# Input weights scaled chunk by chunk, and a first tile projected in f32, in a one-core DeltaNet and sliding-window layer

### Which function is being tuned?

```python
h    = rmsnorm(x, pre_norm_w)
proj = h @ w_in                       # 1024 x 3336
(qa, ka, va, za, ba, aa, qb, kb, vb, zb) = split(proj)
qkv  = silu(causal_depthwise_conv(concat(qa, ka, va), conv_w))    # 4 taps
o_a  = rmsnorm(gated_deltanet(qkv, aa, ba), dn_out_norm_w) * silu(za)   # 4 heads x 128, chunks of 64
o_b  = sliding_window_sink_attention(rope(qb), rope(kb), vb, sinks) * silu(zb)   # 8 query, 2 kv heads x 64
out  = x + rmsnorm(concat(o_a, o_b) @ w_out, post_norm_w)         # w_out 1024 x 1024
```

### Which lines change?

Constants are issued by ScalarE's queue and the sinks as one DMA of whole rows; x of tile 0 is SyncE's first DMA, and `rows` moves to `y_out`. Each chunk c of `w_in` gets a power of two of its own (`w_pow2[:, c]`, per row), from a sum of magnitudes on ScalarE over 1536 columns and a maximum on VectorE over 1800; its high and low halves follow in the same loop, the low one in four parts. The row scales are undone on the transposed x: `copy_xt` moves to ScalarE as 16 copies of 128x128 with a scale per partition (`x_factor`), in every tile. Tile 0 is projected in f32 from the raw chunks into seven banks of its own. The first 8 pieces of tile 1 run ahead of the rest of step 1, and the split of `w_out` moves from step 0 into step 1; its scale is made at the end of step 0.

```diff
@@ sync
-            sp.dma_start(rows[0:48, :], conv_w[0]...)        # and the eight other constants
-                    sp.dma_start(sinks8[:, 4 * half:4 * half + 4],
-                                 sw_sinks[:, half::2].broadcast_to([128, 4])).then_inc(const_loaded, 16)
+            sp.dma_start(x_in[:, :], x[0, 0:TOK, :]).then_inc(x_loaded, 16)
...
-                if c == 0:
-                    sp.wait_ge(cols_t, 1)
-                    sp.dma_start(x_in[:, :], x[0, 0:TOK, :]).then_inc(x_loaded, 16)
+            done(sp, xh_ready, 0)
+            sp.dma_start(x_in[:, :], x[0, TOK:2 * TOK, :]).then_inc(x_loaded, 16)
@@ tensor
+            def first_fills():
+                done(pe, xt_ready, 0)
+                pe.wait_ge(mask_link, 1)
+                for c in range(NC):
+                    pe.wait_ge(w_loaded[c], 64)
+                    for f in FIRST_ORDER:            # V, KVB, K, QB, ZA, ZB, Q
+                        if c == NC - 1 and f == FILL_ZB:
+                            done(pe, conv_in_ready[2], 0)
+                            done(pe, kv_raw_ready, 0)
+                            turn_x(1)
+                        dst = bank[FIRST_BANK[f]]
+                        if f in FILL_COL:
+                            for b in range(4):
+                                col = FILL_COL[f] + 128 * b
+                                last = mm(dst[:, 128 * b:128 * b + 128], w_raw[:, c + 1, col:col + 128], xt_first(c),
+                                          start=c + b == 0, stop=c == NC - 1 and b == 3)
+                        else:
+                            ...
+                            last = mm(dst[:, 0:n_col], xt_first(c), w_raw[:, c + 1, col:col + n_col], ...)
+                    if c < NC - 1:
+                        last.then_inc(w_used, 1)
...
+                if t == 1:
+                    pe.wait_ge(w_lo_ready, LOW_PARTS * NC)
+                    fill(EARLY, ahead=True)          # EARLY = 8
+                    gate_columns(0)
+                    done(pe, gate_b_ready, 0)
+                    for g in range(3):
+                        done(pe, conv_in_ready[g], 0)
@@ scalar
+            act.dma_start(...)                       # eight constants, sinks_raw among them
+            def copy_xt(n):
+                done(act, x_turned, n)
+                if n == 1:
+                    act.wait_ge(w_range_ready, 1)
+                else:
+                    done(act, fill_ready[FILL_Q], n - 1)
+                for s in range(2):
+                    src = bank[6 + s][:, :].bitcast(F16).rearrange("p (c n) -> p c n", c=NC)
+                    for c in range(NC):
+                        last = f(xt_half[:, s, c, :], src[:, c, :], ACT.Identity, scale=x_factor[:, c:c + 1])
+                last.then_inc(xt_ready, 1)
+            def first_step():
+                conv_fill(0, 0, FILL_V)              # its halo copy waits for w_range_ready
+                small_fill(0, 0); query_raw(0); tanh_gate(0, 0, FILL_ZA); copy_xt(1)
+                ...                                  # conv_tanh, conv_fill, w_out_sums(0..3)
+            for c in range(NC):
+                act.wait_ge(w_loaded[c], 64)
+                f(summed, w_raw[:, c + 1, 0:W_SUMMED], ACT.Abs, accum_out=w_sum[:, c:c + 1]).then_inc(sums_ready, 1)
+                if c:
+                    w_high(c - 1)                    # waits w_scale_ready, w_used, w_lo_ready
+            normalise(1)
+            w_high(NC - 1)
@@ vector
+            for c in range(NC):
+                dve.wait_ge(w_loaded[c], 64)
+                link(v.tensor_reduce(w_max[:, at], w_raw[:, c + 1, W_SUMMED:COLS], AX_X, ALU.max, ...))
+                w_low(c - 1, 0)
+                linked(); dve.wait_ge(sums_ready, c + 1)
+                link(v.scalar_tensor_tensor(w_sum[:, at], w_max[:, at], w_sum[:, at], norm_abs[:, at], ALU.max, ALU.mult))
+                w_low(c - 1, 1)
+                ...                                  # two more short operations, w_low parts 2 and 3
+                link(v.reciprocal(x_factor[:, at], w_pow2[:, at]))
+                linked()
+                v.scalar_tensor_tensor(row_scale[:, at], ...).then_inc(w_scale_ready, 1)
+            ...                                      # w_low(7, 0..3) between x_factor, rescale (w_range_ready), mix_f
@@ vector, step 0
+                    gate(0, 0, FILL_ZA)              # gates of tile 0 wait for fill_ready[FILL_Q]
+                    convolve(0, FILL_V, ...); silu(0, 2); convolve(0, FILL_K, ...); gate(0, 0, FILL_ZB)
+                    silu(0, 1); convolve(0, FILL_Q, range(4)); silu(0, 0)
+                    done(dve, g_col_t, 0)
+                    v.tensor_copy(g_cols[:, 0:4], bank[2][:, 0:4]).then_inc(g_cols_used, 1)
+                    w_out_scale()                    # waits for ScalarE's sums, GpSimd's all-reduce
+                    return
@@ vector, step 1: w_out_low(0) to w_out_low(7) at eight places, copy of slot 0 behind the last; copy_xt taken out
```

More of the change, by code:

```diff
@@ L173, in build, with xt_first, fill_bank, x_split @@
         near_dram = nc.dram_tensor("near_scratch", (128, 4 * BLOCK), F32, kind="Internal").ap()
-        rows = x_in[0:57, 0:128]
+        rows = y_out[0:57, 0:128]
+        x_half_1 = y_out[:, :].bitcast(F16).rearrange("p (s n) -> p s n", s=2)
+        x_first = shared
         cols = sb("cols", [128, 57])
         conv_taps = cols[:, 0:48]
-        small = sb("small", [128, 201])
+        small = sb("small", [128, 247])
+        def xt_first(c):
+            return (decay, mt)[c // 4][:, c % 4, :]
+        def fill_bank(t, f):
+            return bank[FIRST_BANK[f] if t == 0 else (t + f) % 2]
+        def x_split(n):
+            return x_half_1 if n == 1 else x_half
         def cut(at, n):
@@ L421, in step, with fill @@
                 queue = iter(PIECES)
[L423 removed]
+                asked = issued = 0
+                def fill(n, ahead=False):
+                    nonlocal asked, issued
                     if not proj:
                         return
[L427 removed]
+                    asked += 0 if ahead else n
+                    while issued < (n if ahead else asked):
+                        issued += 1
                         f, b = next(queue)
@@ L647, in step @@
                 project_out(range(0, 4), out_a_half, False, y_ready)
-            turn_x(0)
-            pe.wait_ge(w_lo_ready, 2 * NC)
+            done(pe, xh_ready, 0)
+            for c in range(NC):
+                last = nc.tensor.transpose(bank[6 + c // 4][:, 128 * (c % 4):128 * (c % 4) + 128],
+                                           x_first[:, 128 * c:128 * c + 128], ident)
+            last.then_inc(x_turned, 1)
             run_steps(pe, step)
@@ L773, in step @@
                     small_fill(t, p)
-                    if not mix:
-                        w_out_high(1)
+                    if first:
+                        w_out_high(4)
                 if mix:
@@ L789, in step @@
                 if proj:
-                    done(act, fill_ready[FILL_QB], t)
-                    if mix:
-                        done(act, pv_ready, m)
-                    f(shared[:, 0:512], bank[(p + FILL_QB) % 2][:, :], ACT.Identity, scale=unscale).then_inc(
-                        q_raw_ready, 1)
+                    query_raw(t)
+                    if first:
+                        w_out_high(6)
                 if mix:
@@ L1039, in step @@
                 gate_steps = gates(t) if proj else None
+                if not mix:
+                    gate(0, 0, FILL_ZA)
+                    convolve(0, FILL_V, [0, 1])
+                    next(gate_steps)
+                    convolve(0, FILL_V, [2, 3], between=gate_steps)
+                    silu(0, 2)
+                    convolve(0, FILL_K, [0, 1, 2], between=gate_steps)
+                    for _ in gate_steps:
+                        pass
+                    convolve(0, FILL_K, [3])
+                    gate(0, 0, FILL_ZB)
+                    silu(0, 1)
+                    convolve(0, FILL_Q, range(4))
+                    silu(0, 0)
+                    done(dve, g_col_t, 0)
+                    v.tensor_copy(g_cols[:, 0:4], bank[2][:, 0:4]).then_inc(g_cols_used, 1)
+                    w_out_scale()
+                    return
                 if mix:
@@ new lines, in _, with w_low @@
+            last.then_inc(xt_ready, 1)
+            def w_low(c, part):
+                if c < 0:
+                    return
+                dve.wait_ge(w_hi_ready, 2 * c + part // 2 + 1)
+                if c and part == 0:
+                    dve.wait_ge(w_lo_ready, LOW_PARTS * c)
+                n = COLS // LOW_PARTS
+                r = slice(n * part, n * part + n)
+                v.scalar_tensor_tensor(w_half[:, c, 1, r], w_raw[:, c + 1, r], row_scale[:, c:c + 1],
+                                       w_half[:, c, 0, r], ALU.mult, ALU.subtract).then_inc(w_lo_ready, 1)
```

426 lines of the change are left out of this document (250 added, 176 removed).

### What does the profiler show before the change?

One profiled execution on the slowest core, in us unless ns is written; L12 is line 12 of the kernel. 1 busy time (PEld: TensorE's weight loads), 2 busy tenths in 40 slices (PEclk: granted clock), 3 DMA queues, 4 the chain that ended last, 5 costly groups with the idle time before them and its releaser, 6 DMA issues.

```text
span 2125.5 us, 60985 instructions
## 1 busy us (share of the span) xinstructions
PE 1991.0 (94%) x25094; PEld 1651.8 (78%) x25094; DVE 1669.5 (79%) x5459; ACT 839.0 (39%) x2616; POOL 522.3 (25%) x811
## 2 busy tenths in 40 slices
PE   0289999999999999999999999999999999999995
PEld 0277888888788888888888888888888888888873
DVE  5987788778778877787887778788877878887773
ACT  0544444333444434344443434344343344443432
POOL 0022222222222222222322222232222223222221
PEclk9999999999999999999999999999999999999996
DMA  7201111100111110011111100111110011111001
GB/s 284 93 4 31 43 44 43 43 24 22 43 43 43 44 43 28 23 37 43 43 43 43 33 22 33 43 43 43 43 34 25 30 43 43 44 43 43 24 15 37
DMA packets 35287, 93.01 MB, mean 44 GB/s; under 512 B 9993, under 2 KB 14402, under 8 KB 33986
## 3 DMA queue, kind: packets, MB, share of 16 engines
q1 hardware_dynamic: 35010, 89.12, 12.8%
HBM read 71.28 MB, written 17.83 MB: 42 GB/s over the span
## 4 chain that ended last, share of the span: by engine, by line
PE 87%; DVE 6%; DMA 4%; ACT 2%; issue 1%; SPq 0%; POOLq 0%; POOL 0%; DVEq 0%; ACTq 0%
PE bank L438 39%; PE bank L625 15%; PE bank L445 10%; PE bank L453 9%; DMA x_in<-near_scratch 2%; PE bank L593 2%; PE bank L582 1%; DVE w_raw L1286 1%; PE bank L416 1%; PE bank L569 1%; PE bank L493 1%; PE bank L470 1%; DVE small L1245 1%; PE bank L475 1%; DVE qkv L912 1%; DMA small<-in_sw_sinks_dram 1%
## 5 line engine op out<-in xcount | busy, mean ns | idle before, releaser
L438 PE MATMUL bank<-xt_half,w_raw 128*128 128x128 f16 x15360 | 934.3, 220 | 54.4 <-DVE w_raw L1286 53.9
L438 PEld LDWEIGHTS bank<-xt_half,w_raw 128*128 128x128 f16 x15360 | 892.3, 99 | 77.2 <-DVE w_raw L1286 54.1
L912 DVE SCALAR_TENSOR_TENSOR qkv<-conv_in,cols,qkv 128x128 f32<-128x128 f32 x1152 | 394.4, 385 | 3.5
L445 PE MATMUL bank<-w_raw,xt_half 128*128 128x264 f16 (+1 forms) x1536 | 268.5, 328 | 0.0
L445 PEld LDWEIGHTS bank<-w_raw,xt_half 128*128 128x128 f16 x1536 | 149.2, 98 | 87.3 <-issue 0.8
L625 PE MATMUL bank<-w_o,inv_t 128*128 128x512 f16 x768 | 172.7, 382 | 2.1 <-DVE inv_t L1219 2.1
L692 ACT ACTIVATE tanh_c<-qkv 128x512 f32<-128x512 f32 x96 | 60.5, 630 | 281.3 <-DVE qkv L912 281.3
L625 PE MATMUL bank<-w_o,out_b_half 128*128 128x512 f16 x768 | 171.0, 379 | 0.0
L625 PEld LDWEIGHTS bank<-w_o,inv_t 128*128 128x128 f16 x768 | 74.2, 98 | 86.7 <-DVE inv_t L1219 2.4
L625 PEld LDWEIGHTS bank<-w_o,out_b_half 128*128 128x128 f16 x768 | 73.9, 98 | 83.1
L1000 DVE TENSOR_TENSOR masks<-x_in,base_inv 128x60 f32<-128x60 f32 (+14 forms) x480 | 108.6, 226 | 21.1 <-DMA x_in<-near_scratch 7.9
(11 more groups left out here) (217 smaller groups left out, 3381.5 us busy)
## 6 DMA issues: line engine op xcount, KB each, us to landing
x_in<-in_x_dram SPq DMA_DIRECT2D x32, 512.0 KB, 3.3
x_in<-near_scratch SPq DMA_DIRECT2D x32, 512.0 KB
y_out<-in_x_dram SPq DMA_DIRECT2D x32, 512.0 KB, 3.3
out_dram<-y_out SPq DMA_DIRECT2D x32, 512.0 KB, 2.8
w_raw<-in_w_in_dram SPq DMA_DIRECT2D x8, 1024.0 KB, 12.3
w_o<-in_w_out_dram SPq DMA_DIRECT2D x8, 512.0 KB, 12.8
w_raw<-in_w_in_dram SPq DMA_DIRECT2D x8, 384.0 KB, 11.2
w_raw<-in_w_in_dram SPq DMA_DIRECT2D x8, 256.0 KB, 12.4
```

The lines of the kernel that those rows point to most:

```text
L438: last = mm(dst[:, 128 * b:128 * b + 128], w_half[:, c, ws, col:col + 128], xt_half[:, xs, c, :], start=(c == 0 and ws + xs == 0), stop=(c ...
L445: last = mm(dst[:, 0:n_col], xt_half[:, xs, c, :], w_half[:, c, ws, col:col + n_col], start=(c == 0 and ws + xs == 0), stop=(c == NC - 1 a ...
L912: last = v.scalar_tensor_tensor(dst, conv_in[:, b, i:i + TOK], tap, dst, ALU.mult, ALU.add)
```

### How long did it take before?

| | us |
|---|---|
| median of three runs | 2124.07 |
| the profiled execution, whole | 2127.47 |
| its span, first to last instruction | 2125.5 |
| TensorE busy in it | 1991.0 (94%) |
| VectorE busy in it | 1669.5 (79%) |
| ScalarE busy in it | 839.0 (39%) |

### Faster or slower?

Change in run time: -1.2%.

The changed kernel takes 2097.25 us (median of 4 runs, 2096.95 to 2097.61), the one before 2123.28 (4 runs, 2122.17 to 2124.18): a ratio of 0.9875 [0.9863, 0.9888], or 26.0 us less. 2085 was forecast, with a range of 2068 to 2105. So the sign and the range held, and the gain was two thirds of the 39 us forecast.

What follows compares the result with a forecast made beforehand. TensorE's own work bounds it after about 94 us; before that, loads, reductions and low halves. T (10) + 92.3 + 67.6 = 169.9 against 209.3, 39.4 less: span 2086.1, plus 2.0, less 3.4, gives 2084.7; range 2068 to 2105.

Steps and rivals of the forecast that it cites:

- rival A: Setup, the forecast itself: VectorE's loop over chunks sets the rate, gain 39 us, own range 2072 to 2098; chance 0.63.
- T: Loads: the time at which all constants have landed, 19.6 us before; forecast 10, bounds 7 to 38.
- the rule of turns: Loads: DMA engines alternate between queues packet by packet, delaying the constants 5 to 6 us; sum about 4 us longer.
- rival B: Loads: constants land late, at 25 to 38 us; landing at 30 gives 2105; chance 0.16 together with Rival E.
- First operand, f32 tile, loop: Setup: TensorE starts at T + 7.0, f32 chunks take 6.0 us, VectorE's loop 6.6; last row scale T + 56.3.
- The turn and tile 0: From last row scale through tile 0's transposes, convolutions and `w_out`'s scale: VectorE begins step 1 at T + 92.3.
- Step 1: From VectorE's begin of step 1 to TensorE's next step marker: 67.6 us, bounds 60 to 71 (60.0 before).
- Later steps: Steps after step 1: `copy_xt` on ScalarE costs 0, with 1.4 us of slack; bounds -0.3 to +0.5 a step.
- Rival D: Every step: ScalarE's 16 copies come too late, costing from 0.34 us a copy on; 2156 at 0.48; chance 0.05.
- Sum: Whole kernel: step 2's marker at T + 159.9 = 169.9 against 209.3, 39.4 us less; span 2086.1, time 2084.7.
- Rival C: Setup and step 1: loop at TensorE's rate, most of the `w_out` split hidden in VectorE's idle time; 2070; chance 0.14.
- Rival E: Loads: `w_in` starts no earlier because constants fill the descriptor path; T near 20, 2095 and up; 0.16 with rival B.

Runs made afterwards that it cites:

- Constants first: The changed kernel with the eight constants on SyncE's queue, ahead of x and `w_in`: 2093.18 us, ratio 0.9854.
- sinks in runs: The changed kernel with the sinks in their old 4-byte pieces on ScalarE's queue: 2109.86 us (three runs), ratio 0.9928.
- early normalisation: The changed kernel with tile 1's normalisation asked for inside the loop over chunks, at chunk 5, instead of behind it: 2093.32 us, ratio 0.9845.
- thin halves: The changed kernel with the low halves of `w_out`'s chunks 1 to 7 set to zero by a memset instead of computed: 2092.9 us, ratio 0.9849.

### Why was the prediction right, and where it was off?

The mechanism of rival A held: the first 94 us in which TensorE stood still are now, from 22.75 us on, the shared work of three engines, at VectorE's 6.45 us a chunk. By steps:

- *T* was the largest miss: 16.0 against 10, +6.0. Of the signs of being wrong that the prediction names, constants after 15 is the one that came. I had added 1.7 us for sharing the DMA engines and taken the value near the lower bound, "because the bytes are few". The term without sharing was sound (8.3, measured 8.8 where nothing stands beside them); the sharing was 5.7 to 7.2 us, by the profile. Bytes did not set it: from 10 to 14 us ScalarE's queue moved 250 packets with hardly a byte in them, beside 255 of SyncE's. The estimate of 5 to 6 us by the rule of turns, which the sum left out, was the nearer one, but its size is in part luck, since about 3 us went before the turns began. Constants first, and sinks in runs, moved T by -7.2 and +11.2 and L566 of step 1 by -5.2 and +10.7. This is rival B's mechanism at its smallest size, below T = 20. Other runs of the same loads show T from 14.5 to 16.0.
- *First operand, f32 tile, loop.* T + 6.8 (7.0), 5.77 us a chunk of f32 (6.0), 6.45 a turn (6.6), last row scale at T + 54.9 (56.3): 1.4 us better. That the masks and the eight copies stand before the first f32 matmul is in the row of 4.05 us idle. In the changed kernel neither TensorE nor VectorE waits for a chunk.
- *The turn and tile 0* came to T + 96.1 at L1181, against 92.3. With the 1.4 won before it, 5.2 us were missing here. Three things that the forecast has no term for make them. Tile 1's normalisation stands before ScalarE's last high half, which starts 1.5 us after its scale where 0.4 was forecast (+1.1). GpSimd changes from elementwise work to the maximum (3.4 us from operand to start), for which L1449 waits 2.46; the factors are there at T + 63.2 (61.0). And the convolution lies on q's rotation: `g_cols_used` comes at T + 92.6 (87.9), 2.6 of it by the run without the rotation. 1.1 + 2.5 + 2.6 = 6.2; the scale of `w_out` gave 0.9 back (3.5 us from there to L1181, forecast 4.4). The early normalisation, which takes the first two away, won 4.3 to 5.0. TensorE's wait before tile 1's transposes grew from the 7 us forecast to 10.4 by the same delay. The forecast treated the all-reduce as done when its operand is, since before it started 0.14 us after it. There GpSimd had been idle 32 us.
- *Step 1* took 69.5 from L1181 to L566 (67.6), inside its bounds. The thin halves show that what VectorE spends on them is on the chain; the forecast had some of it hidden. TensorE's wait of 9.8 before L566 was forecast as 8.
- *Later steps*: 61.55 us each in both kernels. ScalarE's copies take 4.25 (4.0) and are through 1.2 us before they are needed (forecast slack 1.4), no step waits for them. Rival D is ruled out as it stood: 0.27 us a copy, not 0.34. After step 2's L566, 1913.2 us remain (1916.2 before). This 3.0 is scatter and not the change: over all the profiles the rest is 1912.6 to 1916.7. It comes in the main from single steps of 62 to 63.5 us, one to four in each profile, of before too. In the longest of them TensorE waits at L582 (now L627), and the near block's trip through DRAM of 6.2 to 7.2 us stands on the chain.
- *Sum*: +6.0 + 3.8 + 1.9 - 3.0 = +8.7 of span. Of the 12.5 us between the medians (2097.25 against 2084.7) 3.4 are the offset that I subtracted because before's profiled run stood above its median; after's stands 0.3 below. That the last term, which is scatter, came out negative is luck.
- Rival C is ruled out twice: the loop ran at 6.45 us and not at TensorE's 5.77, and VectorE's idle time in step 1 did not take up the low halves. Rival E is too: T was under 20, and no chunk of `w_in` was late; the f32 matmuls waited for VectorE's eighth copy, not for a DMA.

What stays open: how the part of the gain that is not the sinks' splits between the f32 tile and the split of `w_in` by chunk. An f16 tile 0 beside the chunked split would need every row scale turned before it starts, which is another kernel; it was not tried. Nor do the runs show why GpSimd needs 6 to 8 us between the two kinds of operation, or what holds ScalarE's queue back from 3 to 6 us.

### What carries over to other kernels?

Before you move small loads to a second queue "so that nothing stands before them", count their packets, not their bytes: under a full load the queues moved one for one here, and each held the other up; eight hundred small packets ahead of the large load, on one queue, were cheaper. When work that was spread out is pushed together, price what an engine's idle time used to hide (a change of operation on GpSimd, a port shared with VectorE), from the rows of "issue" and from the same operation's duration elsewhere. And a wait just covered by another engine's work (the 2 us maximum over the high half) leaves nothing to win by shortening the cover.

### What did the runs show of the hardware?

- GpSimd starts a partition_all_reduce 5.6 to 5.9 us after an elementwise operation's end if the two follow each other, and an elementwise operation 6.7 to 7.7 us after an all-reduce, in all ten profiles of the changed kernel and its variants (the second all-reduce, at 110.62, is followed by 6.95 us as well). After 19 us or more without work the all-reduce starts 0.14 us behind its operand. The Trainium skill, "GPSIMD Engine Reference", section "2.1 Instruction dispatch", gives about 6 us for the first call of a freshly loaded kernel; here the gap comes at each change, and in both directions.
- Two queues that both have work alternate one packet for one (197 to 192, 123 to 123, 449 to 462), after a first stretch in which they did not (189 to 40). Pieces of 4 bytes go at 100 a us with nothing beside them, and at 75 beside large ones.
- Four of VectorE's scalar_tensor_tensor of 128x128 took 4.08 us beside a GpSimd rotation of 128x512 that reads SBUF, and 1.14 without it.
- TensorE's granted clock fell where it waited: 1.00 (2.4 GHz) from 60 to 70 us, where it was busy 9.71 of 10 us, 0.50 (1.2 GHz) from 74 to 84, after its wait that began at 69.7, and 1.00 again from 86 to 98. The same L566 takes 1.09 us at 108.75, behind a wait of 9.8 us, and 0.60 at 181.66.
